# The second half of a final RMS norm, done in pieces around the last down-projection tiles

### What is the reference?

```python
def rmsnorm(x, g):
    xf = x.astype(F32)
    y = xf * lax.rsqrt(jnp.mean(xf * xf, axis=-1, keepdims=True) + EPS)
    return (y * g.astype(F32)).astype(x.dtype)
...
    xs = xs + 0.5 * sub_gate(ms, 2) * swiglu(sub_in(xs, g, ms, 2), ffn_w_gu[layer, 1], ffn_w_down[layer, 1])

    y_prompt = rmsnorm(xp, final_g)
    y_sample = rmsnorm(xs, final_g)
```

### What was edited?

For the last 512 tokens the norm is split. VectorE multiplies each chunk by its weight alone as soon as the chunk has been squared (dve_fin_weight). After down tile 6 TensorE turns the first four chunks of the four token groups (pe_y_low, 16 turns), and ScalarE copies them out unscaled (act_y_raw). After down tile 7 it turns three further chunks (12 turns), and the last chunk behind them (4 turns; pe_y_high). The squares are summed with the squares as the stationary operand and one column of ones as the moving one (pe_sums_by_token: four matmuls of one column in place of one of 512), so that the sum, and rstd, stand by token on the partitions in 4 columns. Ln and Exp run over 128x4. ScalarE scales the second 512 features by rstd on their way out of PSUM (act_y_scaled), VectorE scales the first 512 in place in SBUF.

```diff
-                        pe_sumsq(s + 1, 1, do - 2)
+                        second = pe_sums_by_token if f == 3 else lambda dc: pe_sumsq(s + 1, 1, dc)
+                        second(do - 2)
                         if do == DC - 1 and f != 2:
-                            pe_sumsq(s + 1, 1, 6)
+                            second(6)
...
+                    if f == 3 and tt == 1 and do == 6:
+                        for tc in range(4, 8):
+                            pe_y_low(tc)
+
+        def pe_sums_by_token(dc):
+
+            s = N_FIN
+            if dc == 0:
+                _, _, freed = banks.take(("ss", s, 1), freed=(rstd_at[s], 3), fixed=7, counts=False)
+                if freed:
+                    PE.wait_ge(*freed)
+            PE.wait_ge(squared[s], DC + dc + 1)
+
+            for c in range(4):
+                mm = PE.matmul(ps[7][:, c:c + 1], sq[dc % 4][:, c * 128:(c + 1) * 128], ones_b[:, 0:1],
+                               start=(dc == 0 and c == 0), stop=(dc == DC - 1 and c == 3))
+            mm.then_inc(sq_summed[s], 1)
+
+        def pe_y_low(tc):
+
+            b, n, freed = banks.take(("y", tc, 0), freed=(y_raw, tc - 3))
+            if freed:
+                PE.wait_ge(*freed)
+            if tc == 4:
+                PE.wait_ge(fin_at, 12)
+            for q in range(4):
+                mm = PE.transpose(ps[b][:, q * 128:(q + 1) * 128], xT[:, q, tc * 128:(tc + 1) * 128], ident[:])
+            mm.then_inc(full[b], 1)
+
+        def pe_y_high():
+
+            at = {}
+            for tc in range(4, 8):
+                at[tc], _, freed = banks.take(("y", tc, 1), freed=(y_lo, tc + 1))
+                if freed:
+                    PE.wait_ge(*freed)
+                if tc == 4:
+                    PE.wait_ge(fin_at, 15)
+                for q in range(3):
+                    PE.transpose(ps[at[tc]][:, q * 128:(q + 1) * 128], xT[:, 4 + q, tc * 128:(tc + 1) * 128], ident[:])
+            pe_sums_by_token(7)
+            PE.wait_ge(fin_at, 16)
+            for tc in range(4, 8):
+                PE.transpose(ps[at[tc]][:, 384:512], xn[0][:, (tc - 4) * 128:(tc - 3) * 128],
+                             ident[:]).then_inc(full[at[tc]], 1)
...
-            pe_sumsq(N_FIN, 1, 7)
-            for tc in range(4, 8):
-                pe_y(tc)
+            pe_y_high()
...
+                if s == N_FIN and dc == 6:
+                    for tc in range(4, 8):
+                        act_y_raw(tc)
...
-            act_rstd(s, 1)
+            if s == N_FIN:
+                act_y_scaled()
+            else:
+                act_rstd(s, 1)
+
+        def act_y_raw(tc):
+            p, s_full, n = whole(("y", tc, 0))
+            ACT.wait_ge(s_full, n)
+            ACT.wait_ge(y_outs[tc % 4], 16)
+            ACT.activation(out=ytok[tc % 4][:, 0:512], in_=p[:], func=AF.Copy).then_inc(y_raw, 1)
+
+        def act_y_scaled():
+
+            s = N_FIN
+            p, _, _ = whole(("ss", s, 1))
+            ACT.wait_ge(sq_summed[s], 16)
+            ACT.activation(out=rtok[:], in_=p[:, 0:4], func=AF.Ln, bias=eps_sb[:, 0:1],
+                           scale=1.0 / D).then_inc(rstd_at[s], 1)
+            ACT.wait_ge(rstd_at[s], 3)
+            ACT.activation(out=rtok[:], in_=rtok[:], func=AF.Exp, scale=-0.5).then_inc(rstd_at[s], 1)
+            ACT.wait_ge(rstd_at[s], 4)
+            for tc in range(4, 8):
+                p, s_full, n = whole(("y", tc, 1))
+                ACT.wait_ge(s_full, n)
+                ACT.activation(out=ytok[tc % 4][:, 512:1024], in_=p[:], func=AF.Identity,
+                               scale=rtok[:, tc - 4:tc - 3]).then_inc(y_lo, 1)
...
-            for tc in range(4, 8):
-                act_y(tc)
...
+        def dve_fin_weight(dc):
+
+            s = N_FIN
+            if dc < DC - 1:
+                DVE.wait_ge(squared[s], DC + dc + 1)
+            else:
+                DVE.wait_ge(x_new[s - 1], 16)
+            DVE.tensor_scalar_mul(out=xT[:, dc, half(1)] if dc < DC - 1 else xn[0][:], in0=xT[:, dc, half(1)],
+                                  scalar1=fg_sb[:, dc:dc + 1]).then_inc(fin_at, 1)
...
+            if s + 1 == N_FIN:
+                for do in range(lead):
+                    dve_fin_weight(do)
             for do in range(lead, DC):
                 dve_resid(s, key, 1, do)
...
+                if s + 1 == N_FIN:
+                    dve_fin_weight(do)
...
-            for dc in range(DC):
-                dve_fin(1, dc)
+
+            DVE.wait_ge(rstd_at[N_FIN], 4)
             for tc in range(4, 8):
-                dve_y(tc)
+                DVE.wait_ge(y_raw, tc - 3)
+                DVE.tensor_scalar_mul(out=ytok[tc % 4][:, 0:512], in0=ytok[tc % 4][:, 0:512],
+                                      scalar1=rtok[:, tc - 4:tc - 3]).then_inc(y_hi, 1)
```

More of the change, by code:

```diff
@@ L164, in build_program @@
         y_lo = sem("y_lo")
+        y_raw = sem("y_raw")
         cpack_at = sem("cpack_at")
@@ L230, in build_program @@
         rc = sb("rc", [128, 8], F32)
+        rtok = sb("rtok", [128, 4], F32)
         sq = [sb(f"sq{i}", [128, H], BF16) for i in range(4)]
@@ L1053, in act_y @@
             ACT.wait_ge(s_full, n)
-            if tc >= 4:
-                ACT.wait_ge(y_outs[tc % 4], 16)
             ACT.activation(out=ytok[tc % 4][:, 0:512], in_=p[:], func=AF.Copy).then_inc(y_lo, 1)
@@ L1374, in dve_y @@
             DVE.wait_ge(s_full, n)
-            if tc >= 4:
-                DVE.wait_ge(y_outs[tc % 4], 16)
             DVE.tensor_copy(out=ytok[tc % 4][:, 512:1024], in_=p[:]).then_inc(y_hi, 1)
```

### What does the profiler show before the change?

The page is one execution under the profiler, slowest core; times in us unless marked ns, Lnnn a source line. Parts: engine busy times, 40 slices in busy tenths (PEclk is TensorE's granted clock), DMA queues, the critical chain, the costliest instruction groups (busy, mean ns, idle before and its releaser), DMA issues.

```text
span 1439.6 us, 21362 instructions; the slowest of 8 cores (1428.7 to 1439.6 us)
## 1 busy us (share of the span) xinstructions
PE 1301.0 (90%) x7702; PEld 645.0 (45%) x7702; DVE 534.6 (37%) x893; ACT 544.7 (38%) x718; POOL 119.9 (8%) x229
## 2 busy tenths in 40 slices
PE   3799999956676989999999999999799999999996
PEld 2344444422232434444444444455566644444443
DVE  2411121346888631211322321157655453112133
ACT  3611111359887531111332112143688754111122
POOL 2111100001111100000001111110000010000000
PEclk9899999987775999999999999999999999999998
DMA  8999870215889965552246997840200245462002
GB/s 185 169 171 157 142 120 9 37 30 77 126 125 151 167 121 89 101 93 42 45 74 113 167 168 131 139 71 26 60 2 11 50 75 104 82 109 43 1 15 103
DMA packets 41661, 133.13 MB, mean 92 GB/s; under 512 B 7704, under 2 KB 10960, under 8 KB 41432
## 3 DMA queue, kind: packets, MB, share of 16 engines
q0 software_dynamic: 33168, 119.81, 51.0%
q1 hardware_dynamic: 7664, 11.73, 2.5%
q10 hardware_dynamic: 728, 0.23, 0.1%
HBM read 245.22 MB, written 6.32 MB: 175 GB/s over the span
## 4 chain that ended last, share of the span: by engine, by line
PE 80%; DMA 6%; ACT 5%; DVE 4%; issue 3%; POOL 0%; DVEq 0%; SPq 0%; ACTq 0%; POOLq 0%
PE pss L527 41%; PE pss L560 20%; DMA s_unit<-mod_w 4%; PE pss L623 3%; PE pss L738 3%; PE pss L880 2%; PE pss L905 2%; PE pss L836 2%; ACT s_hT L1022 2%; PE pss L672 1%; PE pss L502 1%; DVE s_xn L1351 1%; PE pss L469 1%; DMA s_xtok<-xin 1%; DMA s_unit<-lru_w_in 1%
## 5 line engine op out<-in xcount | busy, mean ns | idle before, releaser
L527 PE MATMUL pss<-s_hT,s_unit 128*128 128x512 bf16 x2816 | 618.2, 381 | 9.7 <-ACT s_sg L1067 4.4
L527 PEld LDWEIGHTS pss<-s_hT,s_unit 128*128 128x128 bf16 x2816 | 274.7, 98 | 341.1 <-issue 18.2
L560 PE MATMUL pss<-s_act,s_unit 128*128 128x512 bf16 x1408 | 313.5, 379 | 0.0
L1417 DVE TENSOR_TENSOR s_act<-s_sg,pss 128x512 bf16<-128x512 f32 x176 | 120.6, 687 | 466.1 <-PE pss L527 440.9
L1067 ACT ACTIVATE s_sg<-pss 128x512 f32<-128x512 f32 x176 | 104.4, 596 | 455.2 <-PE pss L527 454.7
L560 PEld LDWEIGHTS pss<-s_act,s_unit 128*128 128x128 bf16 x1408 | 137.5, 98 | 163.2
L1004 ACT ACTIVATE s_sq<-s_xT 128x512 bf16<-128x512 f32 x104 | 63.7, 627 | 281.9 <-DVE s_xT L1368 273.9
L1368 DVE SCALAR_TENSOR_TENSOR s_xT<-pss,s_coefg,s_xT 128x512 f32<-128x512 f32 x96 | 70.8, 749 | 237.5 <-PE pss L560 212.7
L1204 ACT ACTIVATE s_PT<-pss,s_maskb 128x1024 bf16<-128x1024 f32 x96 | 103.2, 1112 | 27.0 <-PE pss L880 27.0
L1848 POOL DMA_DIRECT2D s_unit<-ffn_w_gu x88 | 46.8, 540 | 517.4 <-PE pss L527 218.9
L623 PE MATMUL pss<-s_hT,s_unit 128*128 128x512 bf16 x256 | 68.8, 435 | 10.4 <-ACT s_hT L1022 7.4
(11 more groups left out here) (159 smaller groups left out, 830.8 us busy)
## 6 DMA issues: line engine op xcount, KB each, us to landing
s_unit<-ffn_w_gu POOLq DMA_DIRECT2D x88, 512.0 KB, 9.4
s_unit<-mod_w POOLq DMA_DIRECT2D x72, 512.0 KB, 12.1
s_unit<-ffn_w_down POOLq DMA_DIRECT2D x32, 704.0 KB, 7.8
s_xtok<-xin SPq DMA_DIRECT2D x8, 512.0 KB, 11.6
s_unit<-lru_w_in POOLq DMA_DIRECT2D x16, 256.0 KB, 6.6
y<-s_ytok SPq DMA_DIRECT2D x8, 512.0 KB, 2.6
s_unit<-att_w_qkv POOLq DMA_DIRECT2D x6, 512.0 KB, 15.6
s_unit<-lru_w_out POOLq DMA_DIRECT2D x4, 512.0 KB, 9.1
```

The lines of the kernel that those rows point to most:

```text
L527: mm = PE.matmul(ps[b][:], sv[:, dc, g, :], hT[:, dc, half(tt)], start=(dc == 0), stop=(dc == DC - 1))
L560: mm = PE.matmul(ps[b][:], sv[:, fc, :], act[tt][:, fc, :], start=(fc == 0), stop=(fc == FC - 1))
L1417: DVE.tensor_tensor(out=act[tt][:, j, :], in0=sg[k % 4][:], in1=p[:], op=ALU.mult).then_inc(prod_at[f], 1)
```

### How fast was the old version?

| what | us |
|---|---|
| time of 3 runs, median (lowest) | 1441.56 (1439.23) |
| the profiled execution's own time | 1440.63 |
| its span, slowest core (core 0) | 1439.6 |
| spans of the 8 cores | 1428.7 to 1439.6 |
| TensorE busy | 1301.0 (90%) |
| last down tile's matmuls end | 1419.6 |
| ScalarE and VectorE copies of the last 4 token chunks | 1430.27 to 1436.04 |
| issue of the last store | 1436.1 |

### What did the forecast say?

TensorE bounds up to 1419.6 us, then a serial 20 us tail; with the last down tile near 1422.0, last scaled pair at 1427.5 and binding stores, the end is 1432.7, 6.9 us less. Predicted 1434 us, range 1430.5 to 1438.5.

### Did it help?

Change in run time: -0.4%.

The changed kernel took 1434.24 us, the median of 5 runs (lowest 1432.17), against 1439.23 us for the kernel before, the median of 5 runs (lowest 1436.89). The ratio is 0.996, with a 95% interval from 0.9942 to 0.9978: faster by 3 to 8 us (5.0 by the medians). One run of each kernel (1526.17 and 1667.79 us) had the cores of a die at a lower clock, and the ratio leaves both out.

The account below looks back on a forecast made before the run.

Parts of the forecast that it names:

- The forecast's sum: Whole tail: the four stores end at 1432.7 us, 6.9 us less than 1439.6; they want some 7 us from first issue.
- the end of the last down tile: TensorE ahead of the tail: early turns and sums by token move this end to near 1422.0 us, from 1419.6.
- 16 early turns: Ahead of the last down tile: eight turns there cost 0.87 us, so 16 cost 1.75 us.
- seven sums: Ahead of the last down tile: four weight loads each instead of one, perhaps 0.1 us more for each sum.
- the first scaled pair: Tail, behind Ln and Exp over 4 columns: ready at 1425.6 us, the last pair at 1427.5.
- the last four stores to bind: End of the tail: at 295 GB/s four stores want some 7 us from the first issue, ending at 1432.7.
- most of the 6.16 us of turning, run at a granted clock of 0.64: Tail behind rstd: most of this turning is gone, along with the 4.72 us of multiplications.
- The other side: Tail: exposed weight loads, bank waits and slowed stores end the span at 1442; slower by over 2% had chance 0.01.
- weight loads: Sums by token, in the opposing case: the 28 weight loads stay exposed at 0.1 us each.
- waits for banks: Last turns, in the opposing case: four turns wait in series for ScalarE to free their banks, some 3 us.
- the crowding of the four stores: End of the tail, in the opposing case: four stores issued together slow each other by another 3 us.

### Why the prediction came out right

The forecast was 1434 us, from 1430.5 to 1438.5, and the time was 1434.24 us; the ratio to the kernel before is 0.996 (0.9942 to 0.9978). The forecast's sum took 6.9 us off the end; measured from the norm of the first 512 tokens to the end of the span, every core gained, 6.5 us in the mean. The mechanism of the tail was right. That the time came within 0.3 us is luck: the medians differ by only 5.0 us, the lowest run of the changed kernel is 2 us under its median, and two errors of about 1 us each cancelled.

**The main cause.** Before, the work between rstd of the last 512 tokens and the first of their stores was serial: eight multiplications on VectorE, then the first turns on TensorE, then a copy on each of two engines, 8.6 us in all from the end of Exp (which gives rstd) to the issue of the store. In the changed kernel this piece takes 0.95 us, because a token's rstd is a factor of its row and can be applied to a tile that has been multiplied by its weight and turned already. That the multiplication is the largest part of it was shown by leaving it out of the kernel before: the stretch from the norm of the first 512 tokens to the end fell from 53.7 to 47.75 us, by 6.0 us, against 6.5 for the whole change. Of these 6.0 us, 5.6 are the multiplication's place on the path: from the end of Exp to the first turn it was 5.70 us, and 0.14 us without it. Ln and Exp over 4 columns in place of 512 add 0.9 us (1.55 to 0.65), as read from the chains of waits; no run changes them alone. 2.5 us are given back ahead of the last down tile. In sum the first of the last four stores is issued 6.2 us earlier (39.9 us behind the start of the norm of the first 512 tokens, in place of 46.1), and the end follows it in both kernels by 7 to 8 us.

**The forecast's steps, one by one.**

- It put the end of the last down tile 2.4 us later: 1.75 us for 16 early turns, and about 0.1 us for each of seven sums. It came 2.5 us later, but for other reasons. The turns cost 2.82 us, because four of them wait 0.80 us for a bank that ScalarE is still copying out, and because they take 0.12 to 0.16 us each on the chain. The sums by token were priced with the wrong sign: four weight loads with one moving column each cost 0.08 us on the chain, less than the 0.22 us of the one matmul with 512 columns. With the sums by token kept and the early turns put behind the last down tile, that tile ended 0.3 us earlier than in the kernel before, where the forecast had the sums 0.7 us later. The two errors, 1.1 us too little and 1.0 too much, cancelled by luck.
- It put the sum 2.2 us behind the last down tile, then 0.7 for Ln and Exp, and the first scaled pair 3.6 us behind the tile. Measured were 2.0 and 0.65, and the first store was issued 3.6 us behind the tile.
- It took the last four stores to bind from their first issue on, with 7 us for 2.1 MB from the 295 GB/s of the last 3.5 us before. They took 7.4 us. That they bind was shown by leaving out half the bytes of each: the end came 3.0 us earlier while the last issue stayed where it was. In the kernel before the end lay 7.4 to 7.8 us behind the first issue too, so this term hardly changed. In the middle of the four the queue moves 396 to 412 GB/s; the start and the landing of the last bytes make up the rest. The Trainium skill, "DMA: Bandwidth & Descriptors", section Specifications, gives a fabric ceiling of 435 GB/s and some 358 GB/s as a core's share of HBM. The 412 GB/s measured lie above that share and under that ceiling; whether the neighbouring core was storing at the same time, these traces do not show.
- It booked "most of the 6.16 us of turning, run at a granted clock of 0.64" as gone. The work has left the piece behind rstd. But TensorE's early part of it is no gain: with the 16 turns put back behind the last down tile, and scaled straight out of PSUM, the piece from the last down tile to the end was 11.0 us, as with the early turning; from the norm of the first 512 tokens to the end it took 44.65 us in place of 47.2, and the kernel took 1430.67 us (0.9936 of the kernel before, 0.9915 to 0.9956). Behind the last down tile TensorE has 1.8 us to spare, while the last chunk is added and squared; beside the down tiles, where it was 38.47 of 38.60 us busy before, it has none.
- The clock's part is small. With idle matmuls that kept TensorE at 1.00 through the gap of the kernel before, its 32 turns took 3.70 us in place of 5.4 to 6.3 on the eight cores, and the end came 1.2 us earlier.

**The other side** was that weight loads, waits for banks and the crowding of the four stores would eat the gain, to 1442 us. Of the three, the wait for a bank was real (0.80 us in place of 3). The weight loads were cheaper than what they replaced. The stores do crowd, yet not beyond what their bytes need: 7.4 us for four, and the forecast's sum had them at 7 already.

### What carries over to other kernels?

A factor that is known last is best applied last: whatever commutes with it (weights, layout changes) can run before it is known, and the chain behind it shrinks to one pass. But when work is moved ahead, look at which engine bounds there: work of an idle engine is hidden, work of the bounding engine is paid in full, and a place in the tail where that engine waits for others may be free. And once the tail ends in stores, count their bytes from the first issue: in these runs the end moved with an earlier first issue (2.5 us with the early turning undone) and with fewer bytes (3.0 us with the last four stores halved).

### What did the runs show of the hardware that was not expected?

**Turns alone bring the clock back.** In the kernel before, stretches of core 0 behind its last sum (which ends at 1421.77; the clock is the third number from the right; the last line is a part of the one above it):

```profile
1421.80:1423.80 2.00, 0.00 (x0) 0.00 (x0) 0.31 (x1) 1.32 (x2) 0.00 (x0) 1.00 0.00 0
1423.80:1425.80 2.00, 0.00 (x0) 0.00 (x0) 2.00 (x4) 0.00 (x0) 0.00 (x0) 0.52 0.00 0
...
1429.00:1433.40 4.40, 4.37 (x21) 4.40 (x22) 1.24 (x2) 1.19 (x2) 0.00 (x0) 0.50 0.15 63
1433.40:1435.20 1.80, 1.78 (x13) 1.54 (x11) 0.83 (x2) 0.90 (x2) 0.00 (x0) 0.81 0.77 314
1434.30:1435.20 0.90, 0.88 (x9) 0.64 (x6) 0.69 (x1) 0.31 (x1) 0.00 (x0) 1.00 0.86 355
```

The clock falls to 0.50 (1.2 GHz) while TensorE stands still, stays there through the first two thirds of the turns, and rises again while nothing but turns run; from 1434.30 on it shows 1.00 (2.4 GHz). The Trainium skill, "TensorE: Matmul & The Clock Gate", Part 4, says that the full clock does not engage for transposes. These fp32 turns of 128x128 do not bear that out: they bring the clock up here.

**A fourth store waits to be issued.** In the changed kernel the last store's issue takes 1.13 us on core 7, and 1.08 to 1.14 on all cores; the third takes 0.47 to 0.49, and every other issue 0.33. The line of the store instruction (ns min/median/max, first and last start):

```profile
L1976 SPq DMA_DIRECT2D y<-s_ytok x8: 332/333/1134, 1397.4 to 1425.5; - x8
```

The four issues lie about 0.6 us apart there. With half the bytes in each of the last four stores the last one takes 0.33 us again, at the same distances, and in the kernel before, where they lay 0.9 to 1.7 us apart, too. With the early turning undone they lay 0.7 to 1.0 us apart, and the last took 0.60. So the hold-up comes with whole stores of 512 KB issued close together; what exactly SyncE waits for, no run shows. It seems to cost nothing here: while the last issue is held, the DMA share is 1.02.
